# Moving three modulation blocks out of an attention loop: two behind the layer's output product, one in quarters among matrix products of a state-space mixer

## The edit

Blocks 43 and 44 go to VectorE, beside the output product, where 46 and 47 were, with their `sums` behind steps 22 and 23. Blocks 45 and 46 go to TensorE right behind step 23, ahead of `u_sums(1)`. Block 47 is made on TensorE in quarters, one behind each of the chunks (0, 2) to (0, 5) of the state products, and its `sums` stands behind chunk (1, 0). In the order of the ring its four quarters stand ahead of the matrices (0, 6), (0, 7), (1, 0) and (1, 1).

```diff
-MOD_AT_B = {5 + 10 * i: 43 + i for i in range(3)}
+MOD_AT_B = {}
+MOD_AT_TURN = (45, 46)
+MOD_AT_V, V_PART = 47, {i + 2: i for i in range(4)}
@@ blocks on VectorE, and where their sums stand @@
-DVE_RUNS = [(12, 60, range(37, 43)), (20, 28, range(46, 48)), *((n, 16, (j,)) for n, j in
+DVE_RUNS = [(12, 60, range(37, 43)), (20, 28, range(43, 45)), *((n, 16, (j,)) for n, j in
...
-SUMS_AT = {11: 35, 12: 36, 13: 37, 14: 38, 16: 39, 17: 40, 18: 41, 19: 42, 20: 45, 22: 46, 23: 47, 26: 48, 28: 49, 30: 50, 31: 51,
+SUMS_AT = {11: 35, 12: 36, 13: 37, 14: 38, 16: 39, 17: 40, 18: 41, 19: 42, 22: 43, 23: 44, 26: 48, 28: 49, 30: 50, 31: 51,
            42: 52, 44: 53, 46: 54, 48: 55}
@@ SP, behind step 23 and its transfer of the rows @@
+            for j in MOD_AT_TURN:
+                mod(j)
@@ SP, loads of the state products @@
             for f in range(2):
                 for i in range(8):
+                    if f == 0 and i - 4 in V_PART:
+                        load(("mod", MOD_AT_V), MOD_W[MODS[MOD_AT_V][0]], 0, 128 * MODS[MOD_AT_V][1], V_PART[i - 4])
+                    if f == 1 and i + 4 in V_PART:
+                        load(("mod", MOD_AT_V), MOD_W[MODS[MOD_AT_V][0]], 0, 128 * MODS[MOD_AT_V][1], V_PART[i + 4])
                     dst, sem = place("ms", f, i)
@@ ScalarE @@
             rsqrt(st[:, 6:8], st[:, 4:6], st[:, 8:10], 3)
+            for j in MOD_AT_TURN:
+                mod(j)
             for t2 in range(2):
                 a.wait_ge(S["ln"], 3 + t2)
...
                     v_step(f, i)
+                    if f == 0 and V_PART.get(i) == 3:
+                        mod(MOD_AT_V)
@@ VectorE @@
-            v.wait_ge(S["mod_sum"], 48)
+            v.wait_ge(S["mod_sum"], 45)
             v.wait_ge(S["sq"], 2)
@@ TensorE @@
+            for j in MOD_AT_TURN:
+                mod(j)
             u_sums(1)
+            sums(MOD_AT_TURN[-1])
             for pc in range(8):
                 u_turn(1, pc)
...
                     p.wait_ge(*landed("ms", f, i))
                     v_chunk(("vl", f, i), slot("ms", f, i).rearrange("p (d r m) -> p d r m", d=8, r=2), UL,
                             64 * (i // 4) + 32 * f + 8 * (i % 4))
+                    if f == 0 and i in V_PART:
+                        mod_part(MOD_AT_V, V_PART[i])
+                    if f == 1 and i == 0:
+                        sums(MOD_AT_V)
```

More of the change, by code:

```diff
@@ L248, in tables @@
         for i in range(8):
+            if f == 0 and i - 4 in V_PART:
+                ring.use(("mod", MOD_AT_V, V_PART[i - 4]), slots)
+            if f == 1 and i + 4 in V_PART:
+                ring.use(("mod", MOD_AT_V, V_PART[i + 4]), slots)
             ring.use(("ms", f, i), slots)
             bank.use(("vl", f, i), GV)
+            if f == 0 and V_PART.get(i) == 0:
+                bank.use(("mod", MOD_AT_V), GM)
     for f in range(2):
```

## The program it belongs to

```python
mod = c_act @ w_mod[l] + b_mod[l]                      # first two layers
shift, scale, gate = jnp.split(mod, 3, axis=-1)
...
sh1, sc1, gt1, sh2, sc2, gt2 = adaln(c, w_mod[layer], b_mod[layer])   # second block, 6 * 2048 columns
h_lat = modulate(rmsnorm(x_lat, norm_mix_pre[layer]), sh1[:, None], sc1[:, None])
...
bu = jnp.einsum('btgh,gph->btgp', u, b_bar)            # S5: inputs of the states
_, states = lax.associative_scan(_lin_rec_combine, (a, bu), axis=1, reverse=reverse)
...
x_lat = x_lat + gt1[:, None] * rmsnorm(y_lat, norm_mix_post[layer])
```

## Where the time went without the edit

| what | us |
|---|---|
| time, median of 3 runs | 2722.93 |
| lowest and highest | 2718.51, 2725.67 |
| span of the profiled execution, first to last instruction | 2716.7 |
| TensorE busy in it | 2456.1 (90%) |
| VectorE busy | 1765.3 (65%) |
| ScalarE busy | 1033.7 (38%) |
| bytes moved | 699.75 MB, 258 GB/s on the mean |

### Profiler output for the unedited kernel

How to read it: one execution, slowest core, us unless ns; L and a number is a source line. 1 busy time by engine, 2 the same in 40 slices (tenths; PEclk the granted TensorE clock), 3 DMA queues, 4 the chain that set the end, 5 groups by cost and what they waited for, 6 DMA issues and landing times.

```text
span 2716.7 us, 42528 instructions
## 1 busy us (share of the span) xinstructions
PE 2456.1 (90%) x17951; PEld 2036.2 (75%) x17951; DVE 1765.3 (65%) x2719; ACT 1033.7 (38%) x1552; POOL 178.8 (7%) x290
## 2 busy tenths in 40 slices
PE   5799999798879899989986958799799999999998
PEld 1488887566656688789765847588698898998986
DVE  4657889688776765357845846667755477654545
ACT  0253343344452324333323312444444444343443
POOL 1112323111100000101000000000000000000000
PEclk7799999899999999979998955999899999999999
DMA  9969998788658789969954768878655678655553
GB/s 355 335 222 357 358 351 303 245 290 297 251 201 297 258 318 319 347 219 356 340 187 176 260 177 277 311 242 272 211 157 188 205 271 276 236 186 186 186 171 109
DMA packets 317517, 699.75 MB, mean 258 GB/s; under 512 B 13648, under 2 KB 14160, under 8 KB 312464
## 3 DMA queue, kind: packets, MB, share of 16 engines
q1 hardware_dynamic: 298496, 627.29, 67.1%
q0 software_dynamic: 18560, 67.66, 7.0%
q10 hardware_dynamic: 272, 2.10, 0.2%
HBM read 646.78 MB, written 56.49 MB: 259 GB/s over the span
## 4 chain that ended last, share of the span: by engine, by line
PE 72%; DVE 15%; DMA 8%; ACT 2%; issue 2%; SPq 0%; DVEq 0%; ACTq 0%
PE bank L2227 71%; DVE arena L1390 5%; DMA ring<-in_a_w_in 3%; DMA ring<-in_w_mod 3%; DVE ring_lo L1390 3%; DVE sm L1390 2%; DVE arena L1398 1%; PE bank L2230 1%; PE bank L2462 1%; DMA ring<-in_kv_w 1%; DVE LT L1398 1%; DMA arena<-arena 0%; DVE MSB L1390 0%; ACT att_w_hi L996 0%; DVE arena L1395 0%
## 5 line engine op out<-in xcount | busy, mean ns | idle before, releaser
L1390 DVE TENSOR_TENSOR ring_lo<-ring,w_hi 128x1024 fp32r<-128x1024 f32 (+1 forms) x380 | 427.6, 1134 | 357.2 <-ACT w_hi L996 333.8
L996 ACT CAST w_hi<-ring 128x1024 fp32r<-128x1024 f32 x316 | 330.2, 1048 | 472.1 <-PE bank L2227 471.9
L1390 DVE TENSOR_TENSOR ring_lo<-ring,att_w_hi 128x1024 fp32r<-128x1024 f32 x192 | 232.9, 1221 | 183.5 <-ACT att_w_hi L996 183.1
L996 ACT CAST att_w_hi<-ring 128x1024 fp32r<-128x1024 f32 x192 | 197.5, 1048 | 381.6 <-PE bank L2227 127.6
L2227 PE MATMUL bank<-in_hi,w_hi 128*128 128x256 f32 x1024 | 288.8, 282 | 1.1 <-ACT n L943 1.1
L2227 PE MATMUL bank<-in_lo,w_hi 128*128 128x256 f32 x1024 | 288.9, 282 | 0.0
L2227 PE MATMUL bank<-in_hi,ring_lo 128*128 128x256 f32 x1024 | 288.5, 282 | 0.0
L2227 PE MATMUL bank<-w_hi,hid_lo 128*128 128x512 f32 x640 | 256.9, 401 | 3.9 <-DVE ring_lo L1390 3.9
L2227 PE MATMUL bank<-att_w_hi,att_hi 128*128 128x512 f32 x512 | 209.6, 409 | 8.8 <-DVE LT L1398 4.3
L2227 PE MATMUL bank<-ring_lo,att_hi 128*128 128x512 f32 x512 | 205.4, 401 | 0.0
L2227 PE MATMUL bank<-att_w_hi,att_lo 128*128 128x512 f32 x512 | 203.8, 398 | 0.0
(11 more groups left out here) (272 smaller groups left out, 5009.5 us busy)
## 6 DMA issues: line engine op xcount, KB each, us to landing
ring<-in_w_mod SPq DMA_DIRECT2D x192, 1024.0 KB, 9.1
ring<-in_a_w_in SPq DMA_DIRECT2D x64, 1024.0 KB, 10.5
ring<-in_w_mlp_in SPq DMA_DIRECT2D x64, 1024.0 KB, 5.3
ring<-in_w_mlp_out SPq DMA_DIRECT2D x64, 1024.0 KB, 5.1
ring<-in_kv_w_mod SPq DMA_DIRECT2D x32, 1024.0 KB, 11.4
ring<-in_b_w_in SPq DMA_DIRECT2D x32, 1024.0 KB, 7.2
ring<-in_kv_w SPq DMA_DIRECT2D x32, 1024.0 KB, 6.4
ring<-in_s_w_glu SPq DMA_DIRECT2D x32, 1024.0 KB, 5.5
```

Source lines behind the costliest of these rows:

```text
L996: a.copy(whi(h), raw_half(h)).then_inc(*o.up("whi"))
L1390: return v.tensor_tensor(dst, x, y, op).then_inc(*(to or o.up("dve")))
```

## On the chip

New time over old: 1.0026, so close to no change.

The changed kernel took 2727.76 us (median of 20 runs, 2718.01 to 2734.04) and the kernel before 2720.26 us (20 runs on the same chip, 2711.77 to 2731.40). The ratio is 1.0026 [1.0017, 1.0035]: 4.6 to 9.5 us slower, under the 0.3% that I counted as a change. The forecast was +5.1 us. The profiled execution has a span of 2723.6 us, 6.9 more than before. (A run is 1.7 us longer than its span, 2725.28 against 2723.6. Most of the 6.2 us that I put between the median and the span of before is that its profiled execution was a fast one, 2718.51 us. The term stands on both sides of my sum and cancels.)

What follows compares the result with a forecast made beforehand. TensorE's work was taken as 72% of the chain, each place read by itself. -15.7 (loop) + 0.5 (behind step 23) + 20.3 (state products) = +5.1 us, so 2728.0 us; range 2713 to 2739, the forecast's own 2723 to 2732.

Steps and rivals of the forecast that it cites:

- the 6.2 us: Whole kernel: amount by which the median of the runs lies above the span, added to reach the forecast time.
- The loop: Attention loop: taking out blocks 43 to 45 and their sums gains 15.7 us, bounds 0 and 18.
- two pairs at the low clock: Attention loop: two pairs of items run at the low clock without dense blocks, losing 2.3 us of the gain.
- The first rival: Attention loop: without dense blocks it stays at 1.2 GHz, 1.15 us per pair, net +8.6 to +20.6 us; chance 0.23.
- Two blocks behind step 23: Layer norm and rearranging transfers cover blocks 45 and 46 on TensorE; cost 0.5 us, bounds 0 and 5.
- third rival: Rearranging transfers: DMA engines are full, two late MB cost 5 us, net +9.6 us, 2732.5; chance 0.07.
- Block 47 among the state products: State products of f = 0: quarters' work 7.8 us plus waits delay the scan by 20.3 us, bounds 12.5 and 22.
- The waits of quarters three and four: State products: ring slots free too late, so these quarters wait 5.1 and 7.4 us for their loads.
- quarter two without a wait: State products: needed 5.4 us after its load is issued, there after 5.1, so no wait.
- My sign of failure: State products: the prediction is wrong if the granted clock in this stage is not 0.50.
- the second rival: State products run at 2.4 GHz, net -10.0 us; about -5 if only from quarter one on; chance 0.12.
- The fourth rival: State products: the quarters' loads are hidden, only their work of 7.8 us counts, net -7.4 us, 2715.5; chance 0.04.

Runs made afterwards that it cites:

- without 47: The kernel of second half with block 47's loads and products taken out; 2705.39 us, ratio 0.9934 to the kernel before.
- later use: The changed kernel with the same order of loads, each quarter of block 47 multiplied two chunks later, behind (0, 4) to (0, 7); 2708.36 us, ratio 0.9950.
- three behind: The changed kernel with block 47 whole behind step 23 too, its 4 MB issued ahead of the rearranging transfers; 2717.33 us, ratio 0.9981.
- quarters alone: The kernel before with only block 47 in quarters as in the changed kernel, blocks 43 to 45 still in the loop; 2743.15 us, ratio 1.0071.
- second half: The changed kernel with block 47's quarters behind chunks (1, 0) to (1, 3), each loaded behind its chunk's matrix, `sums(47)` behind (1, 6); 2706.82 us, ratio 0.9948.
- in order: The changed kernel with each quarter of block 47 loaded right behind the matrix of the chunk it follows; 2710.83 us, ratio 0.9960.
- kept awake: The kernel of second half with 56 needless matmuls on TensorE ahead of the turning; 2712.44 us, ratio 0.9957 to the kernel before.

## Looking back

### Why the prediction was right

**The loop: right in its mechanism, and so close partly by luck.** -14.75 was forecast there, and it is -15.2. I chose two pairs at the low clock, 2.3 us; the trace has two low stretches, which cost about 0.9 us (items 10 to 12) and 1.4 us (item 26). Their number isn't fixed, though: without 47 has one such stretch, later use three, and the loops of the seven kernels without dense blocks are 69.6 to 73.0 us long. Those of the two kernels with dense blocks are 86.2 and 82.3. So other executions could have shown 9 to 17 us here. One of my reasons was wrong: I took the gate spreads from t = 18 on to keep the clock up, but the second low stretch holds the gate spread of t = 26, which took 2.02 us where the other three took 1.11. `sums(45)` behind step 20 was put at 0.95; steps 20 to 23 shrink from 91.87 to 90.89. The first rival (a loop without dense blocks falls to 1.2 GHz) did not come in any of the seven.

**Two blocks behind step 23: near in price, by two errors of opposite sign.** I had the eight loads landed at about the issue of the rearranging transfers. Step 23 ends 15.3 us earlier than in before; with that taken off, I had the sixth at about 1561, 4.9 us after its issue like a load alone, and the last at 1568. The sixth landed at about 1565, before any transfer was issued, so the loads were already behind one another; the last was some 7 us late. By my own rule each MB that still moves costs 2.5 us. Yet the stretch grew by 0.8 us only, where I took 0.5, and that is the rearranging wait's own growth (13.50 to 14.31). The squares, late by about 7 us, stayed hidden because the cover was 10.77; 4.28 of it is left. Three behind shows the third rival's price as I had worked it out, 2.3 us a MB against 2.5, with four MB more ahead of the transfers; why the one late load cost less is not shown.

**Block 47 among the state products: right, by two errors of opposite sign.** The sum was 20.3 and it is 19.7. The waits of quarters three and four were forecast at 5.1 and 7.4 and measured at 4.90 and 7.43: the time of a load from the chunk that frees its slot, as stated. I had quarter two without a wait; it waited 1.44, because the clock rose behind the first quarter and the chunk ahead of it took 2.13 us instead of 3.44. In quarters alone the clock was still low there, and quarter two didn't wait. This short chunk and its wait nearly cancel: the load had been issued before the chunk began, so a faster TensorE only waited longer. The second short chunk, 2.76 us, did count, since its end let the load of quarter three go; that is 0.7 us, about what lies between 20.3 and 19.7. My sign of failure "the granted clock in this stage is not 0.50" thus came true in four windows, and moved the sum by less than 1 us. It is the weaker form of the second rival (the clock rises from quarter one on), which the waits ended after two chunks.

**The sum: right.** -15.2 - 0.2 + 19.7 is +4.3; +0.9 ahead of the loop and +1.7 behind the scans, where nothing was changed, make the span's 6.9. The 20 runs of each give +7.1 [4.6, 9.5], which holds the forecast of +5.1. With a loop that differs by some 4 us between executions of the same code, that it came so near is in part luck. The fourth rival (the quarters' loads are hidden) is refuted by the waits for the order as it was, and realised by later use and second half, where the order or the place differs: -14 us both, against my -7.4, since the block's work, which I had counted with all its 7.8 us, then costs 2.0 us (in an execution with a raised clock) or 0.6 us (hidden beside the scan).

The fastest kernels of the study that do the whole work are thus second half and later use, at 0.995 of the kernel before, and in order at 0.996. Their intervals overlap, so the runs don't rank them.

### What to carry to other kernels

Before work is put beside a stream of loads through a ring, write down for each load which use frees its slot and when it is wanted: at 5 to 7 us from slot to landing, three of four loads came too late, and a use two chunks later in the same order took all but 1.35 us of the waits away. Place work where the engine is off the chain, not where it is idle or where the loads are easy: by the profiles the same block cost 19.7 us ahead of the scan's start and 0.6 beside the scan. A change that measures as nothing can hold a gain worth keeping; time its parts alone.

### What was not expected of the hardware

- The quarters showed in the clock of a stage that had stood at 0.50, but not each time. In later use the windows behind two quarters are at 0.86 and 0.99; in the changed kernel the one behind the first quarter is at 0.71, and the one with the wait of 4.90 us is down at 0.57. Yet in second half the four quarters among the chunks of f = 1 left the clock at 0.50 in every window, while in kept awake the same four, at the same places, saw windows of 0.93 and 1.00. In before's trace the chunks alone, busy 4.00 of 4.00 us, stood at 0.50. What decides it is not shown.
- One load issued at about 1560 landed only at 1575 when rearranging transfers came in from 1567 on. That is 15 us against 4.9 alone, and yet the rearranging wait itself grew by 0.8 us only. With 4 MB more ahead of it (three behind), it grew by another 7.9, to 22.22.
